# Half-row steps, a new place for tile 0's memory chunks, and a finish in halves, in a fused encoder block

### Which function is being tuned?

```python
h = x
h = h + hybrid_mixer(rms_norm(h), ...)          # latent attention | conformer convolution, one output matmul
# memory cross-attention
q = rms_norm(h) @ w_mem_q                       # 1024 x 1024, 4 heads of 256
k, v = split(rms_norm(mem) @ w_mem_kv)          # 1024 x 2048: once, for all rows
h = h + softmax(q @ k.T / 16) @ v @ w_mem_out   # 1024 x 1024
# PEER: 8 heads x 16 of 16384 experts for each row
hn = rms_norm(h)
s = (hn @ w_peer_query) . peer_sub_keys         # 16 sets of 128 sub-key scores
idx, gates = product_top_k(s, 16)               # 128 experts of a row
a = gelu(peer_u[idx] . hn)                      # gathers rows of 4 KB
h = h + (a * gates) . peer_v[idx]               # gathers rows of 4 KB
out = rms_norm(h)
```

### What was edited?

In tile 0, memory_1 chunks 5, 6 and 7 each run one step later in the list, the last behind the scores, and the scaled copy of the values goes from ScalarE to VectorE. In all tiles the residual adds, the scaled memory output and the scaled inputs are made in halves of a row, and TensorE starts on the first half; VectorE now scales the first bank and ScalarE the second. Tile 1's input load moves back in the sync queue. The last tile's sum, square, scale and store go by halves, with a Sqrt activation put ahead of them and the two stores on two queues.

```diff
          + gemm("mix_out") + [("mix_add",), ("turn", "mem_input"), ("gain", "mem_input"), ("mem_root",), ("mem_rinv",)]
-         + gemm("memory_1", 5, 6) + gemm("mem_query") + [("query_copy",)] + gemm("memory_1", 6, 7)
-         + [("turn", "mem_query"), ("keep", "mem_query")] + gemm("memory_1", 7) + [("memory_save", 1)]
-         + [("mem_scores",), ("mem_max",), ("mem_exp",), ("turn", "mem_probs"), ("keep", "mem_probs"),
+         + gemm("mem_query") + [("query_copy",)] + gemm("memory_1", 5, 6)
+         + [("turn", "mem_query"), ("keep", "mem_query")] + gemm("memory_1", 6, 7)
+         + [("mem_scores",), ("mem_max",), ("mem_exp",)] + gemm("memory_1", 7)
+         + [("memory_save", 1), ("turn", "mem_probs"), ("keep", "mem_probs"),
             ("mem_values",), ("mem_scale",), ("turn", "mem_output"), ("keep", "mem_output")]
          + gemm("mem_out") + [("mem_add",), ("turn", "peer_input"), ("gain", "peer_input"), ("peer_root",),
                               ("peer_row",)]
...
             def transposed_x(t):
                 rows = slice(t * P, (t + 1) * P)
                 if t:
-                    sp.wait_ge(mo_ready, t)
+                    sp.wait_ge(mo_ready, 2 * t)
                 sp.dma_start(tb[:, :, :], dram["xT"][rows, :, :]).then_inc(x_landed, 16)
...
             def inputs(t):
                 rows = slice(t * P, (t + 1) * P)
                 if t:
-                    sp.wait_ge(h_remembered, t)
+                    sp.wait_ge(h_remembered, 2 * t)
...
-            inputs_at = {chunks_before(t, ("mem_add",)) + WRING: t + 1 for t in range(TILES - 1)}
+            inputs_at = {chunks_before(t, ("mem_add",) if t else ("quarter_copy", 1)) + WRING: t + 1
+                         for t in range(TILES - 1)}
...
-            sp.wait_ge(stored, 16 * TILES)
+            sp.wait_ge(y_normed, 2 * LAST + 3)
+            sp.dma_start(out[LAST * P:, half(0)], y[:, LAST % 2, half(0)]).then_inc(stored, 16)
+            sp.wait_ge(stored, 16 * (TILES + 1))
...
             def memory_save(t, half):
-                if half == 0:
-                    act.wait_ge(mem_rinv_ready, 1)
-                act.wait_ge(*used_all(0, f"memory_{half}"))
-                rows = mem_k_row if half == 0 else mem_v
+                if half:
+                    return
+                act.wait_ge(mem_rinv_ready, 1)
+                act.wait_ge(*used_all(0, "memory_0"))
                 for m in range(MEM_TILES):
-                    act.activation(rows[:, m, :], ((g01, g23)[half], acc[:, :])[m], ACT.Copy,
+                    act.activation(mem_k_row[:, m, :], (g01, acc[:, :])[m], ACT.Copy,
                                    scale=m_rinv[:, m:m + 1]).then_inc(mem_saved, 1)
...
             def gain(t, what):
                 g_t = mem_gT if what == "mem_input" else ffn_gT
-                act.wait_ge(*bank_filled(t, what, 0))
+                act.wait_ge(*bank_filled(t, what, 1))
                 for b in range(4):
-                    last = act.activation(ta[:, b, :], bank(t, what, 0)[:, b * P:(b + 1) * P], ACT.Copy,
-                                          scale=g_t[:, b:b + 1])
-                last.then_inc(drained, 1)
+                    last = act.activation(ta[:, 4 + b, :], bank(t, what, 1)[:, b * P:(b + 1) * P], ACT.Copy,
+                                          scale=g_t[:, 4 + b:5 + b])
+                    if b == 2:
+                        act.wait_ge(gained, 2 * t + (1 if what == "mem_input" else 2))
+                last.then_inc(drained, 2)
...
             weights_of(ALL_BEATS - 1)
-            finish_root(TILES - 1)
-            store(TILES - 1)
+            act.activation(root[:, 0:1], ss[:, 0:1], ACT.Sqrt, scale=1.0 / D, bias=eps[:, 0:1])
+            for n in range(2):
+                act.wait_ge(y_ready, LAST + n + 1)
+                act.activation(row_of(LAST)[:, half(n)], y[:, LAST % 2, half(n)], ACT.Square,
+                               accum_out=last_ss[:, n:n + 1]).then_inc(y_root_ready, 1)
+            act.wait_ge(y_normed, 2 * LAST + 1)
+            act.activation(f_root, f_ss, ACT.Sqrt, scale=1.0 / D, bias=eps[:, 0:1]).then_inc(y_root_ready, 1)
+            act.wait_ge(y_normed, 2 * LAST + 4)
+            act.dma_start(out[LAST * P:, half(1)], y[:, LAST % 2, half(1)]).then_inc(stored, 16)
...
+            def memory_save(t, half):
+                if half == 0:
+                    return
+                dve.wait_ge(mem_half_made, 1)
+                dve.tensor_scalar(mem_v[:, 0, :], g23, m_rinv[:, 0:1], None, ALU.mult).then_inc(mem_saved, 1)
+                dve.wait_ge(*used_all(0, "memory_1"))
+                dve.tensor_scalar(mem_v[:, 1, :], acc[:, :], m_rinv[:, 1:2], None, ALU.mult).then_inc(mem_saved, 1)
...
             def mix_add(t):
                 dve.wait_ge(*used_all(t, "mix_out"))
-                dve.tensor_tensor(h[:, :], h[:, :], g01, ALU.add).then_inc(h_mixed, 1)
+                for b in range(2):
+                    at = slice(b * 512, (b + 1) * 512)
+                    dve.tensor_tensor(h[:, at], h[:, at], g01[:, at], ALU.add).then_inc(h_mixed, 1)
...
-                dve.wait_ge(*bank_filled(t, what, 1))
-                dve.tensor_tensor(ta[:, 4:8, :], bank(t, what, 1).rearrange("p (b t) -> p b t", t=P),
-                                  g_t[:, 4:8].unsqueeze(2).to_broadcast([P, 4, P]), ALU.mult).then_inc(drained, 1)
+                dve.wait_ge(*bank_filled(t, what, 0))
+                dve.tensor_tensor(ta[:, 0:4, :], bank(t, what, 0).rearrange("p (b t) -> p b t", t=P),
+                                  g_t[:, 0:4].unsqueeze(2).to_broadcast([P, 4, P]), ALU.mult).then_inc(gained, 1)
...
-                dve.wait_ge(mo_ready, t + 1)
-                dve.tensor_tensor(row_of(t).rearrange("p (h d) -> p h d", d=MEM_DIM),
-                                  g01.rearrange("p (h d) -> p h d", d=MEM_DIM),
-                                  linv[:, 0:4].unsqueeze(2).to_broadcast([P, MEM_HEADS, MEM_DIM]), ALU.mult) \
-                   .then_inc(mo_row, 1)
+                for b in range(2):
+                    at = slice(b * 512, (b + 1) * 512)
+                    dve.wait_ge(mo_ready, 2 * t + b + 1)
+                    dve.tensor_tensor(row_of(t)[:, at].rearrange("p (h d) -> p h d", d=MEM_DIM),
+                                      g[:, b, :].rearrange("p (h d) -> p h d", d=MEM_DIM),
+                                      linv[:, 2 * b:2 * b + 2].unsqueeze(2).to_broadcast([P, 2, MEM_DIM]), ALU.mult) \
+                       .then_inc(mo_row, 1)
...
-                dve.tensor_tensor(y[:, t % 2, :], h[:, :], g01, ALU.add).then_inc(h_remembered, 1)
+                for b in range(2):
+                    at = slice(b * 512, (b + 1) * 512)
+                    dve.tensor_tensor(y[:, t % 2, at], h[:, at], g01[:, at], ALU.add).then_inc(h_remembered, 1)
...
+            last_y = y[:, LAST % 2, :]
+            dve.wait_ge(v_used_pe, ALL_BEATS)
+            dve.wait_ge(v_used_dve, ALL_BEATS)
+            for n in range(2):
+                dve.tensor_tensor(last_y[:, half(n)], acc[:, half(n)], last_y[:, half(n)], ALU.add).then_inc(y_ready, 1)
+            dve.wait_ge(y_root_ready, of_tile(LAST, 2, 2))
+            dve.tensor_tensor(f_ss, last_ss[:, 0:1], last_ss[:, 1:2], ALU.add).then_inc(y_normed, 1)
+            dve.wait_ge(y_root_ready, of_tile(LAST, 2, 3))
+            dve.reciprocal(f_rinv, f_root).then_inc(y_normed, 1)
+            dve.wait_ge(y_normed, of_tile(LAST, 2, 2))
+            for n in range(2):
+                dve.scalar_tensor_tensor(last_y[:, half(n)], last_y[:, half(n)], f_rinv, final_g[:, half(n)],
+                                         ALU.mult, ALU.mult).then_inc(y_normed, 1)
...
                 elif which == "mem_query":
-                    is_drained(t, "mem_input", 1)
+                    pe.wait_ge(gained, 2 * t + 1)
                 elif which == "mem_out":
-                    is_drained(t, "mem_output", 1)
+                    is_drained(t, "mem_output", 0)
                 elif which in ("peer_0", "peer_00"):
-                    is_drained(t, "peer_input", 1)
+                    pe.wait_ge(gained, 2 * t + 2)
                 elif which == "peer_1":
...
+                elif which in SECOND_BANK and k == 4:
+                    is_drained(t, SECOND_BANK[which], 1)
...
+                        if which == "memory_1" and stop and m == 0:
+                            last.then_inc(mem_half_made, 1)
...
+                elif what in ("mem_input", "mem_output", "peer_input"):
+                    ready = {"mem_input": h_mixed, "mem_output": mo_row, "peer_input": h_remembered}[what]
+                    row = {"mem_input": h, "mem_output": row_of(t), "peer_input": y[:, t % 2, :]}[what]
+                    for n in range(2):
+                        pe.wait_ge(ready, 2 * t + n + 1)
+                        fill(t, what, n, row_blocks(row, n))
...
-                is_drained(t, "mem_probs", 1)
                 if first_of(t):
```

(32 more changed lines are left out.)

### Where does the old version spend its time?

One profiled execution on the slowest core, in us unless ns is written; L12 is line 12 of the kernel. 1 busy time (PEld: TensorE's weight loads), 2 busy tenths in 40 slices (PEclk: granted clock), 3 DMA queues, 4 the chain that ended last, 5 costly groups with the idle time before them and its releaser, 6 DMA issues.

```text
span 1756.6 us, 14485 instructions
## 1 busy us (share of the span) xinstructions
PE 1292.9 (74%) x3748; PEld 628.7 (36%) x3748; DVE 1276.1 (73%) x2671; ACT 679.8 (39%) x1913; POOL 1044.8 (59%) x1033
## 2 busy tenths in 40 slices
PE   7998877967767677887768667996777756555555
PEld 3444334643323333653423323663333311111111
DVE  1910668888656877979655877979665998988776
ACT  1322335753422434954322243974323232222221
POOL 1000256776655666777665666776665677777774
PEclk9999998999999888999888978999899976876886
DMA  9364899999999999999999999999999999999997
GB/s 324 119 244 135 306 409 409 392 409 410 409 408 410 409 395 410 390 396 409 409 409 409 409 394 393 406 388 410 409 410 409 409 409 409 409 408 407 408 409 276
DMA packets 188833, 667.00 MB, mean 380 GB/s; under 512 B 22352, under 2 KB 26832, under 8 KB 188496
## 3 DMA queue, kind: packets, MB, share of 16 engines
q0 software_dynamic: 147456, 536.94, 77.2%
q1 hardware_dynamic: 40720, 127.06, 19.3%
q10 hardware_dynamic: 576, 2.10, 0.3%
HBM read 663.91 MB, written 2.10 MB: 379 GB/s over the span
## 4 chain that ended last, share of the span: by engine, by line
DMA 39%; PE 25%; POOL 14%; ACT 8%; issue 7%; DVE 7%; SPq 0%; DVEq 0%; ACTq 0%; POOLq 0%
DMA ring<-in_peer_v,idx 29%; POOL ring L644 14%; PE acc L1517 9%; DMA ring<-in_peer_u,idx 7%; PE g L1340 4%; ACT arena L778 2%; DVE ring L1219 2%; PE g L1333 2%; PE acc L1333 2%; DMA wring<-in_w_in 1%; PE tp L1455 1%; DVE y L1236 1%; PE tp L1279 1%; PE g L1322 1%; PE g L1326 1%
## 5 line engine op out<-in xcount | busy, mean ns | idle before, releaser
L1517 PE MATMUL acc<-ring,diag 128*128 128x512 f32 x1024 | 614.3, 732 | 349.3 <-DMA ring<-in_peer_v,idx 319.4
L644 POOL DMA_INDIRECT ring<-in_peer_u,idx x512 | 524.1, 1024 | 508.8 <-DVE idx L1185 192.6
L1219 DVE CUSTOM_DVE_ANT_0 ring<-ring,g 128x1024 f32<-128x1024 f32 x500 | 604.2, 1215 | 76.2 <-DMA ring<-in_peer_u,idx 73.6
L644 POOL DMA_INDIRECT ring<-in_peer_v,idx x512 | 514.4, 1005 | 183.8 <-issue 137.9
L1517 PEld LDWEIGHTS acc<-ring,diag 128*128 128x128 f32 x1024 | 209.7, 224 | 672.2 <-issue 604.1
L1236 DVE SCALAR_TENSOR_TENSOR y<-ring,weight,y 128x1024 f32<-128x1024 f32 x196 | 251.4, 1283 | 178.1 <-DMA ring<-in_peer_v,idx 166.7
L874 ACT ACTIVATE gelu_a<-a_all 128x2 f32<-128x2 f32 x256 | 51.6, 202 | 647.3 <-DVE a_all L1219 646.7
L1340 PE MATMUL g<-wring,ta 128*128 128x512 f32 x608 | 285.5, 611 | 11.0 <-ACT ta L793 7.7
L1340 PEld LDWEIGHTS g<-wring,ta 128*128 128x128 f32 x608 | 119.8, 199 | 167.9 <-issue 149.6
L778 ACT ACTIVATE arena<-ident,conv_wT 128x128 f32<-128x128 f32 x372 | 116.7, 388 | 41.2 <-PE tp L1455 40.8
L877 ACT ACTIVATE weight<-gate,gelu_a 128x1 f32<-128x1 f32 x512 | 123.0, 287 | 8.4
(11 more groups left out here) (198 smaller groups left out, 1096.3 us busy)
## 6 DMA issues: line engine op xcount, KB each, us to landing
wring<-in_w_peer_query SPq DMA_DIRECT2D x56, 512.0 KB, 6.8
wring<-in_w_in SPq DMA_DIRECT2D x32, 512.0 KB, 8.2
wring<-in_w_mix_out SPq DMA_DIRECT2D x32, 512.0 KB, 7.1
wring<-in_w_mem_q SPq DMA_DIRECT2D x32, 512.0 KB, 7.2
wring<-in_w_mem_out SPq DMA_DIRECT2D x32, 512.0 KB, 6.8
wring<-in_w_mem_kv SPq DMA_DIRECT2D x16, 512.0 KB, 4.6
ring<-in_peer_u,idx POOLq DMA_INDIRECT x512, 10.4
ring<-in_peer_v,idx POOLq DMA_INDIRECT x512, 10.4
```

Source lines behind the costliest of these rows:

```text
L644: pool.indirect_dma_start(ring[:, number % RING, :], None, dram[table], bass.IndirectOffsetOnAxis(ap=idx[:, t % 2, s:s + 1], axis=0)) \
L1219: dve.tensor_tensor_reduce(out=ring[:, number % RING, :], in0=ring[:, number % RING, :], in1=row_of(t) if in_sbuf else g23, scale=1.0, sca ...
L1517: ins = pe.matmul(acc[:, b * 512:(b + 1) * 512], diag[:, n % DIAGS, :], ring[:, number % RING, b * 512:(b + 1) * 512], start=beat == 0, st ...
```

### What were the times without the change?

| | before |
|---|---|
| median of 3 executions | 1759.91 us |
| profiled execution, its time / its span | 1758.68 us / 1756.6 us |
| PE / DVE / ACT / POOL busy | 1292.9 / 1276.1 / 679.8 / 1044.8 us |
| bytes moved by DMA, mean rate | 667.00 MB, 380 GB/s |
| expert gathers' share of the 16 DMA engines | 77.2% |

### What did the forecast say?

The prediction took the gathers as the bound from the first expert list on, and tile 0's chain of small steps ahead of that; 11 us there plus 1.5 us at the end made 12.5 us, so 1747.5 us, range 1743 to 1754.5.

### Faster or slower?

New time over old: 0.9941, so faster.

The changed kernel took 1751.29 us (median of 4 executions, 1748.59 to 1751.60), the kernel before 1760.01 us beside it (4 executions, 1757.41 to 1761.58). The ratio is 0.9941, 95% interval 0.9925 to 0.9958. By the medians that is 8.7 us less; by the ratio, taken of 1760 us, it is 10.4 us, interval 7.4 to 13.2 us. The profiled execution has a span of 1749.2 us against 1756.6.

A forecast was written before the change was run, and what follows sets the result against it.

The forecast's parts named there:

- clock term: Tile 0's values matmuls: with the idle hole ahead of them filled, they run at 2.4 GHz, 3.0 us less.
- query term: Tile 0's query matmuls start near 114.9 us instead of 118.44, with memory_1 chunk 5 behind them and half sums: 3.5 us.
- late query chunks: Query chunks, needed 3.5 us earlier behind 2 MB of constants, land late; with VectorE's extra instructions slowing gathers, about 1761 us.
- wait ahead of the values: Tile 0, values waiting for one bank and VectorE's copies: they come another 0.6 us earlier.
- steps behind the values: Tile 0, between the values' end at 155.71 and 158.93 us: halves cut 3.2 us to about 1.4, 1.8 us.
- second residual: Tile 0's second residual add, made in halves: 1.1 us.
- tile 1's input load: Sync queue during tile 0: this load out of the way of the query chunks gives about 1 us.
- The finish: End of the kernel: table load of 1.28 us goes ahead of the last sum, halves roughly pay their overhead: 1.5 us.
- Later tiles: Half-row steps of tiles 1 to 3 lie beside saturated gathers and should bring about nothing.

### Why was the prediction right, and which sizes were off?

The changed kernel took 1751.3 us against 1760.0 (ratio 0.9941, interval 0.9925 to 0.9958); forecast were 1747.5 us, 1743 to 1754.5. By the trace the steps gave 9.0 us ahead of the first gather and 1.5 at the end, 10.5 in all, of the 12.5 forecast.

**The cause, as forecast.** Tile 0's chain of small steps sets when the first expert gather starts, and behind it DMA is nearly full (at 395 to 405 GB/s on average between the first gather and the last). The first gather started at 189.45 us instead of 198.44, and the finish became 1.5 us shorter. Six variants go with this: the earlier the first gather, the earlier the end, within what the ratios resolve:

| kernel | first gather, us | its lead plus the finish, us | gain by the ratio of 1760 us |
|---|---|---|---|
| changed | 189.45 | 10.5 | 10.4 (7.4 to 13.2) |
| changed, whole rows in tiles 1 to 3 | 188.87 | 11.1 | 9.7 (6.7 to 12.5) |
| changed, tile 1's input load at its old place | 189.47 | 10.5 | 7.9 (4.9 to 11.1) |
| changed, constants six chunks later | 192.72 | 7.2 | 7.0 (4.6 to 9.7) |
| changed, old order of tile 0's chunks | 193.81 | 6.1 | 5.5 (2.5 to 8.4) |
| before, new order alone | 193.92 | 4.5 | 4.6 (2.3 to 6.7) |
| before, hole filled with unneeded matmuls | 197.00 | 1.4 | -0.7 (-2.8 to 1.6) |

**The order was worth about half or more, the half rows the rest.** The new order alone brought the first gather 4.5 us forward; taking it out of the changed kernel gave 4.4 us back, and 4.6 stayed with the half rows. Both figures have an uneven clock in them. With the new order alone the query matmuls took 15.64 us instead of 14.01, 1.6 us lost; with the half rows and the old order the values took 4.98 us instead of the 6.75 of the kernel before, behind a wait just as long, 1.8 us won. If both are taken out, an estimate from these numbers is about 6 us for the order and 3 for the half rows. These are single executions, and whether the slow query matmuls belong to the order itself was not tested.

**The clock term was right.** Forecast were 3.0 us from the values (the matmuls of the probabilities with the memory's values) at the higher clock; they took 3.69 us instead of 6.75, so 3.1. The idle 3.5 us in which TensorE waited for the softmax was the cause: with only that hole filled by unneeded matmuls the values took 3.72 us at a granted clock of 1.00, and with the old order put back the hole of 3.49 us and a slow stretch came back (4.98 us, so not always the full 6.75). All six kernels that have work in this hole ran the values in 3.69 to 3.72 us, and both that have none ran them slowly. The Trainium skill, page "TensorE: Matmul & The Clock Gate", section "What's actually happening", says "the default state is throttled, and activity releases the throttle". The traces agree in this stretch: 0.61 of full clock behind a stretch with no matmul in it, 1.00 behind a filled one.

**The query term was mis-sized, 1.8 us instead of 3.5.** The prediction let the query matmuls start near 114.9 us and counted all of it. They started at 114.75, but then waited 1.60 us, up to 121.77, for one of their chunks: 2.1 MB of constants stand ahead of it in the same queue. In the kernel before, TensorE worked on a memory chunk first, and no such wait shows; but with half rows and the old order a wait of 1.06 us was there all the same, so that chunk hid the load only just. The prediction named late query chunks only as part of what could bring the time to 1761 us and charged nothing for them in its sum. With the loads of these constants put six chunks later in the queue the query matmuls ran through in 14.00 us, and the step behind them began at 128.16 us instead of 130.46, 0.4 of it by an earlier start, which shows that the constants were the cause. There they held up the memory chunk behind the queries instead, for 3.84 us, so that the first gather came 3.3 us later.

**The other terms of tile 0.** The wait ahead of the values gave 0.4 us (forecast 0.6), the steps behind the values 1.9 (1.8), the second residual 1.1 (1.1). A further 1 us was put down to tile 1's input load moved out of the way of the query chunks. The stretch from the expert queries to the first gather did become 0.7 us shorter, but with the load at its old place the first gather came at 189.47 us all the same: this reason was wrong. Together 9.0 us instead of the 11 forecast.

**The finish was right.** 1.5 us, forecast 1.5: from VectorE's last product to the end it was 10.0 us and is 8.5, and the load of the Sqrt table, 1.28 us, now runs ahead of the last sum. The four other kernels with the new finish took 8.1 to 8.5 us there, the two others with the old one 10.3 and 11.8. The Trainium skill, page "ScalarE: Activation LUTs", section "What ACT_TABLE_LOAD costs", gives 1283 ns for the load and about 1380 ns more for a drain. The load agrees; the drain does not show here, as the Sqrt of the kernel before began at 1751.76 us, 1.30 us after the load's start at 1750.46, and the load itself began 0.01 us after the instruction ahead of it ended. Worked out from the page, moving the load would be worth an estimated 2.7 us; the measurement decides.

**Later tiles neither gained nor lost.** With whole rows in tiles 1 to 3 the ratio was 0.9945 (0.9929 to 0.9962) against 0.9941, so no difference shows; one below some 3 us could not be seen.

**What stays open.** In the profiled executions the lead shrank from 9.0 us at the first gather to 6.3 at the last; with whole rows in tiles 1 to 3 it went from 9.6 to 4.5, with the old order from 4.6 to -0.6. All seven changed kernels lost 1.9 to 5.5 us there, the one with only the hole filled, whose lead was 1.4 us, 3.0. These are single executions against one single trace of before, which is 1.2 to 2.2 us faster than the medians of that kernel, and two executions of the same steps differed by 2 us at gather 48. In the changed kernel 3.6 us were gone by that gather, at 279 us, and the slices from 219 to 306 us moved 391 and 394 GB/s instead of 409 and 409: 33 GB/s less over 43.7 us are 1.4 MB, an estimated 3.5 us at 409 GB/s. Which wait held the gathers back there was not looked into. So part of the loss is likely that one trace, but this is not shown. By the ratios the table shows no loss for certain; by the medians (1760.0 to 1760.9 us before) every kernel gained 0.9 to 3.0 us less than its lead plus the finish. Whether part of the loss is systematic was not settled.

### What carries over to other kernels?

When a ramp of small dependent steps stands ahead of a stretch with full DMA, shorten the ramp and leave the rest alone: its lead arrived at the end here to within 3 us. Put independent matmuls into the wait that idles TensorE, rather than at a place where it was busy anyway, since that also keeps the clock up for the short matmuls behind the wait. Before a step is moved ahead of its filler, add up what stands in the queue before its weights: the filler may have been hiding a load, and that load has to go where no chunk is due.

### What did the runs show of the hardware?

- In tile 0's memory stage a wait of 3.48, 3.49 and 3.84 us with no matmul was each time followed by the lower clock (0.61 and 0.80 on average in the 8.7 us window behind it, 0.50 in one of 2 us). The same wait did not always cost the same: values of 6.75 us in one execution and 4.98 in another.
- A slow stretch also came with shorter holes: with the new order alone the query matmuls began at a clock of 0.50, after 9.18 us of matmuls and idle pieces of 1.31 and 0.85 us with 1.09 us of transposes between them, and lost 1.6 us. In one execution each, why it fell there is open.
- A float32 matmul of 128 by 512 shows as two rows at the full clock (seven made 14 rows in 6.17 us), so it takes 0.88 us; a filler sized from one row is twice too long.
